# Expert products with tokens stationary on halves and quarters of the array, on one Trainium2 core

## The chip, the core and the metric

The program runs on one core of a Trainium2 (trn2) chip, in one launch. The time is that of the device in microseconds, taken as the median of several runs; the kernel before has a median of 1752.47 us over 3 runs (1751.86 to 1755.07). All data are float32. The engines are named as in the profile: PE is the matrix engine (PEld its weight load), DVE the vector engine, ACT the scalar engine, POOL GpSimd, SP the queue that issues the weight transfers.

## What is computed

One inference step of a two-layer backbone on 128 context tokens and 256 latent tokens (T = 384 tokens of width D = 1024). Each layer has a mixer and then a hierarchical mixture of experts; the change is in the experts alone. There are 16 experts in 4 groups; each token goes to two experts of its best group, so 768 (token, expert) pairs are spread over 16 experts:

```python
def hier_moe(h, w_grp, b_grp, w_exp, b_exp, w_gate, w_up, w_down):
    t = h.reshape(-1, D)
    grp_logits = (t @ w_grp + b_grp).astype(f32)
    g_top = jnp.argmax(grp_logits, axis=-1)
    ...
    top_v, top_i = lax.top_k(sel, TOP_K)
    wts = p_g * jax.nn.softmax(top_v, axis=-1)
    ...
    hid = jax.nn.silu(jnp.einsum('td,edf->tef', t, w_gate)) * jnp.einsum('td,edf->tef', t, w_up)
    hid = hid * gates[..., None].astype(hid.dtype)
    return jnp.einsum('tef,efd->td', hid, w_down).reshape(B, L, D)
```

An expert has gate and up weights of 1024 x 512 and down weights of 512 x 1024.

## The kernel before

The weights of the whole program are one stream of tiles of 1 MB (128 partitions x 2048 words), which SP loads in order into a ring of six slots. SP waits on the counter `w_used` before it overwrites a slot; PE waits for a slot's load with `tile_in`. An expert uses six tiles: four for gate and up, two for down, 6.29 MB together.

`moe_block` is called for each of the two layers. First the router (`route_pe`, `route_act`, `route_dve`) computes the logits, picks the experts, counts how many tokens each has and sorts the tokens by expert. If no expert has more than CAP = 96 tokens, the `gathered_*` functions run (they do in this case), otherwise the `general_*` ones. In the gathered path:

- Expert 0 runs on tokens that the router picked directly (FTOK), while POOL writes all token rows to DRAM in sorted order and reads them back. After expert 0, `turn_sorted` on PE transposes the sorted rows (6 transposes of the last two experts' selections, 48 of token blocks); ACT and DVE store them as TOK, with the 1024 features on the partitions (`sorted_stored`). ACT stores the selections first (L1450), and PE goes on after the second group of four transposes only when that is stored.
- Each expert takes a window of 96 columns of TOK (`first` is the expert's offset, loaded into a register of PE). Gate and up, L1406: a block of 128 x 128 weights is the stationary operand and the 96 tokens stream through it; for each of four `f` (128 hidden features) gate and up take 8 such products each, so 64 products. ACT takes the Silu of the gate (L1466), DVE multiplies it by the up part into HIDG (L1542), with hidden features on the partitions.
- Down, L1421: HIDG (128 hidden features x 96 tokens) is stationary and 512 columns of weights stream, 8 products. DVE copies the 96 rows out of the accumulation banks in two halves of 512 columns (L1554), and ACT sends the rows to DRAM (`rows`). ROWE has two buffers, used in turn by the two experts of a `pair`; the loop runs over pairs.
- The last two experts' rows are kept in ROWE. During the last expert POOL has gathered, for each token, its rows of the other experts; DVE weighs and adds them (`mix`, L1523 and L1524), PE transposes the sums (`turn_mixed`, L1363) and DVE adds them to the state XT (`add_mixed`, L1532). At the end PE multiplies the two kept experts' rows by their selections (L1439, L1440), and DVE adds those (L1567).

Each engine runs its own list in program order; the order is written by hand, and semaphores tie the lists together. In the profile one float32 product on PE is two LDWEIGHTS and two MATMULs ("passes"), so L1406 has 128 MATMULs for an expert and L1421 has 16; a transpose is one MATMUL.

Of the kernel before, what the change touches and what calls it, by code (L numbers as in the profile page):

```python
# [43 lines left out]
CAP = 96  # L44
ARENA = 30880
# [156 lines left out]
def build(nc, xT, cst, rcst, vec, sinkr, ckT, cv, zgla, zrwkv, wrt, brt, dec2, wa2, wstream,  # L202
# [12 lines left out]
    with ctx:  # L215
# [872 lines left out]
        def moe_block(l, at, end, squares):  # L1088
# [50 lines left out]
            SLG = area(o4 + 4 * CAP, 2 * CAP, b=2, s=CAP)  # L1139
# [12 lines left out]
            FTOK = ROWE[:, 0, 0:KC * CAP].rearrange("p (k s) -> p k s", k=KC)  # L1152
            assert o6 + 9 * CAP + 6 <= ARENA - T - 6
# [12 lines left out]
            (s_ga, s_hg, s_hd, s_tr, s_sgt, s_ou, s_ous, s_rout, s_y, *s_rin) = expert_sems = tuple(  # L1166
                lent(tag + n) for n in (
                    "turned_blocks_ready", "blocks_stored_by_act", "blocks_stored_by_dve",
# [54 lines left out]
            def route_act(act):  # L1223
# [12 lines left out]
                for x in range(3):  # L1236
                    at, n = SLOTS - KEPT * CAP + P * x, min(P, (KEPT + 1) * CAP + 1 - P * x)
                    act.dma_start(rows[at:at + n], ZROW[0:n]).then_inc(s_zr, 16)
# [10 lines left out]
                for j in range(2):  # L1249
                    act.wait_ge(s_tp, j + 1)  # L1250
                    act.activation(ROWE[:, 0, 4 * j * CAP:(4 * j + 4) * CAP], bank(2 + j, 4 * CAP), ACT.Copy).then_inc(s_tf, 1)
# [93 lines left out]
            with nc.Block() as block:  # L1345
# [5 lines left out]
                FINAL_BANKS = (6, 7, 0, 1, 4, 5, 2, 3)  # L1351
# [5 lines left out]
                def gathered_pe(pe):  # L1357
# [27 lines left out]
                    def pair(i, last=False, first_pair=False):  # L1385
                        def sorted_tokens(u):
                            first = pe.value_load(OFFI[0:1, bass.ds(i * 2 + u, 1)], min_val=0, max_val=SLOTS)
                            return lambda k: TOK[:, k, bass.ds(first, CAP)]

                        tokens_of = [lambda k: FTOK[:, k, :], None] if first_pair else [sorted_tokens(u) for u in range(2)]  # L1390
                        for u in range(2):
                            e = i * 2 + u
                            if first_pair and u == 1:
                                pe.wait_ge(s_sl, 1)
                                tokens_of[1] = sorted_tokens(1)
                                pe.wait_ge(s_hg, 6)
                                pe.wait_ge(s_hd, 6)
# [28 lines left out]
                            if first_pair and u == 0:  # L1426
                                turn_sorted()
# [1196 lines left out]
```

## Time and profile before

| what | value |
|---|---|
| median of 3 runs | 1752.47 us (1751.86 to 1755.07) |
| the profiled execution | 1752.56 us |
| its span in the trace | 1750.8 us |
| PE busy, share of the span | 1587.1 us, 91% |
| DVE, ACT, POOL busy | 582.4, 450.7, 264.9 us |
| gate and up products (L1406), PE busy, both layers | 462.1 us |
| down products (L1421), PE busy, both layers | 225.3 us |
| read from HBM | 304.35 MB |

The span is the time between the first and the last instruction of the trace; 1.76 us of the profiled execution lie outside it. The busy time of an engine counts each moment once, though its instructions overlap; a MATMUL's own duration (275 ns for L1406) is longer than the distance to the next, because they are pipelined. The distance between starts is what counts on PE.

### The profile page before, as it was taken

How to read it: one execution, taken by the hardware profiler on the slowest of the kernel's cores; microseconds unless marked ns; L12 is line 12 of the kernel's file. 1: busy time of each engine (PE TensorE's matmuls, PEld its weight loads, DVE VectorE, ACT ScalarE, POOL GpSimd, SP SyncE). 2: the span in 40 equal slices, each digit the busy share in tenths (PEclk: the TensorE clock that was granted, in tenths of full speed). 3: DMA queues.
4: the chain of work that ended last, by engine and by line, in shares of the span. 5: the costliest groups of instructions: out<-in, count | busy, mean ns of one | idle time of the engine just before them, and what ended most of it. 6: DMA issues, size and time to landing. Idle time of an engine off the chain costs nothing. (4 is left out here: it accounts for less than half of the span.)

```text
span 1750.8 us, 34888 instructions
## 1 busy us (share of the span) xinstructions
PE 1587.1 (91%) x14350; PEld 1167.9 (67%) x14351; DVE 582.4 (33%) x1456; ACT 450.7 (26%) x1044; POOL 264.9 (15%) x260
## 2 busy tenths in 40 slices
PE   3997968979999999959998899988878899999997
PEld 1554555557888888635557777777754787788884
DVE  2004663151111111540306766676633411111115
ACT  3014553131000000120135666565431200000001
POOL 0000040020000000010045555454400200000010
PEclk9998898989999999979999999898989999999999
DMA  9234638448888888712300000000023678888881
GB/s 389 101 111 157 279 141 355 176 176 330 311 311 313 320 322 319 309 49 96 108 13 5 6 6 4 6 6 5 6 88 120 267 283 321 320 320 311 324 340 79
DMA packets 54037, 328.33 MB, mean 188 GB/s; under 512 B 6646, under 2 KB 10038, under 8 KB 18712
## 3 DMA queue, kind: packets, MB, share of 16 engines
q1 hardware_dynamic: 43632, 290.07, 43.2%
q0 software_dynamic: 5184, 18.88, 2.8%
q10 hardware_dynamic: 5096, 17.58, 2.5%
q8 instruction: 95, 1.56, 0.4%
q14 instruction: 30, 0.25, 0.0%
HBM read 304.35 MB, written 22.16 MB: 186 GB/s over the span
## 5 line engine op out<-in xcount | busy, mean ns | idle before, releaser
L1406 PEld LDWEIGHTS ps<-arena,ring 128*128 128x128 f32 x4096 | 462.1, 192 | 18.0 <-issue 16.5
L1406 PE MATMUL ps<-arena,ring 128*128 (+1 forms) x4096 | 462.1, 275 | 3.0 <-DVE arena L1517 1.9
L1421 PE MATMUL ps<-ring,arena 128*96 128x512 f32 x512 | 225.3, 592 | 0.0
L296 PE MATMUL ps<-HT,ring 128*128 128x384 f32 x544 | 181.3, 497 | 14.2 <-PEq L365 8.2
L1466 ACT ACTIVATE arena<-ps 128x96 f32<-128x96 f32 x128 | 32.2, 251 | 613.3 <-PE ps L1406 608.7
L1542 DVE TENSOR_TENSOR arena<-arena,ps 128x96 f32<-128x96 f32 x128 | 32.6, 255 | 407.3 <-ACT arena L1466 407.3
L296 PEld LDWEIGHTS ps<-HT,ring 128*128 128x128 f32 x544 | 105.7, 195 | 89.6 <-issue 20.4
L1421 PEld LDWEIGHTS ps<-ring,arena 128*96 128x96 f32 x512 | 81.0, 163 | 118.2 <-issue 118.2
L1587 POOL DMA_INDIRECT arena<-moe_rows,arena x12 | 11.4, 952 | 610.6 <-DMA moe_rows<-arena 607.5
L296 PE MATMUL ps<-arena,ring 128*128 128x384 f32 x256 | 85.5, 498 | 18.9 <-DVEq L1988 18.9
L1554 DVE COPY arena<-ps 96x512 f32<-96x512 f32 x64 | 44.0, 687 | 172.1 <-PE ps L1421 171.6
L296 PEld LDWEIGHTS ps<-arena,ring 128*128 128x128 f32 x256 | 49.9, 195 | 54.5 <-DVEq L1988 19.5
L2393 PEld LDWEIGHTS ps<-ring 64*64 64x64 f32 x1536 | 52.9, 143 | 36.5 <-DVE ring L2250 17.6
L320 PE MATMUL ps<-ring,arena 128*32 128x256 f32 x768 | 53.9, 434 | 22.3 <-DMA ring<-wstream 13.1
L2393 PE MATMUL ps<-ring 64*64 64x32 f32 x1536 | 59.2, 228 | 13.0 <-DVE ring L2250 8.3
L2393 PE MATMUL ps<-ring,arena 64*64 64x32 f32 x1536 | 61.7, 232 | 2.4 <-DVE arena L2275 2.3
L2393 PEld LDWEIGHTS ps<-ring,arena 64*64 64x64 f32 x1536 | 55.5, 149 | 7.5 <-issue 4.3
L320 PEld LDWEIGHTS ps<-ring,arena 128*32 128x32 f32 x768 | 25.5, 122 | 46.5 <-DMA ring<-wstream 17.6
L1983 DVE SCALAR_TENSOR_TENSOR arena<-arena,vecs,HT 128x384 f32<-128x384 f32 x48 | 26.9, 631 | 78.7 <-PE ps L296 76.8
L2060 ACT ACTIVATE arena<-ps 128x384 f32<-128x384 f32 x35 | 17.2, 491 | 131.4 <-PE ps L296 87.7
L1879 POOL TENSOR_TENSOR arena<-arena 128x768 f32<-128x768 f32 x8 | 14.8, 1849 | 216.6 <-ACT arena L1860 216.6
L798 POOL COPY arena<-arena 64x256 f32<-64x256 f32 x24 | 11.9, 495 | 234.4 <-POOLq L606 232.9
(346 smaller groups left out, 2040.2 us busy)
## 6 DMA issues: line engine op xcount, KB each, us to landing
ring<-wstream SPq DMA_DIRECT2D x272, 1024.0 KB, 6.7
moe_rows<-arena ACTq DMA_DIRECT2D x28, 384.0 KB, 6.8
arena<-moe_tokens POOLq DMA_DIRECT2D x12, 512.0 KB, 7.9
moe_rows<-arena ACTq DMA_DIRECT2D x4, 512.0 KB
consts<-cst ACTq DMA_DIRECT2D x1, 1655.0 KB, 17.2
XT<-xT ACTq DMA_DIRECT2D x1, 1536.0 KB, 11.1
yT<-HT SPq DMA_DIRECT2D x3, 384.0 KB, 3.2
arena<-wa SPq DMA_DIRECT2D x1, 1024.0 KB, 5.2
```

Of the source, the lines that this page charges most:

```text
L296: mm = pe.matmul(bank(m % 8), w[:, k, m % 2 * P:m % 2 * P + P], rhs[:, k, :], start=k == 0, stop=k == KC - 1)
L320: mm = pe.matmul(bank(b, 256)[32 * g:32 * g + 32], SC[:, k, :], w[:, a, g, :], start=k == 0, stop=k == KC - 1)
L798: pool_g(pool.tensor_copy(ZVG[h, g, :, FIRST[s] + a], GVR[h, :, n]))
L1406: mm = pe.matmul(bank(f % 2, CAP, CAP * w), wt[:, k, f % 2 * P:f % 2 * P + P], tokens_of[u](k), start=k == 0, stop=k == KC - 1)
L1421: mm = pe.matmul(bank(4 + j, 512)[0:CAP], HIDG[:, f, :], wt[:, f, :], start=f == 0, stop=f == 3)
L1466: act.activation(SLG[:, f % 2, :], bank(f % 2, CAP), ACT.Silu).then_inc(s_silu, 1)
L1542: dve.tensor_tensor(HIDG[:, f, :], SLG[:, f % 2, :], bank(f % 2, CAP, CAP), ALU.mult).then_inc(s_hid, 1)
L1554: dve.tensor_copy(ROWE[0:CAP, u, 512 * j:512 * j + 512], bank(4 + j, 512)[0:CAP]).then_inc(s_ous, 1)
L1879: pool_o.inc(pool.tensor_tensor(dt(KDF), dt(KDF), kb, ALU.mult))
L1983: last = dve.scalar_tensor_tensor(out=XM[x % 2][:, k, :], in0=XX[:, k, :], scalar=V[:, V_MU + KC * mu + k:V_MU + KC * mu + k + 1], in1=HT[ ...
L2060: act.activation(dst, src, func).then_inc(s_pjc, 1)
L2393: mm = pe.matmul(bank(o, 32, 32 * n)[h], dn(left)[h, d, n], right[h, d, n], start=True, stop=True)
```

## The change

The roles of the operands in gate and up are exchanged: the tokens become the stationary operand and the weights stream. An expert's 96 tokens are split into MANY = 64 and FEW = 32. For each block of 128 input features (`k`), two products with the 64 tokens stand side by side on the two column halves of the array (gate on one, up on the other), each with 256 columns of weights streaming; then four products with the 32 tokens stand on the four column quarters, each with 128 columns streaming. The hidden rows then have tokens on the partitions; ACT and DVE make Silu and product there (HIDR), and PE turns them (`turn_hidden`, four transposes for each half of the hidden features) so that hidden features are on the partitions again; DVE stores them as HIDG. Down is split in the same way: for each `f`, two products with 64 tokens on the halves (512 columns each), four with 32 tokens on the quarters (256 columns each).

Around it: ACT copies the expert's window of TOK into a fixed place TOKE for the next expert (`tokens_in`), so PE loads no offset; PE itself counts the weight tiles as used; the loop is over experts, not pairs; ROWE's buffer 0 serves all experts but the last; ACT copies the 32-token rows out and DVE the 64-token rows; in the last expert `turn_mixed` and `add_mixed` stand at other places; the banks of the last products are taken in another order. The weight tiles are laid out on the host so that a tile holds four `k` of gate and up (or two `f` of down). The `general_*` path follows the new layout and isn't run here.

```diff
+MANY, FEW = 64, 32
+GU = 256 + 128
...
+            HIDR = area(o7, 2 * GU, h=2, c=GU)
+            TOKE = area(o7 + 2 * GU, KC * CAP, k=KC, s=CAP)
...
-                            for f in range(4):
-                                pe.wait_ge(s_hid, e * 4 + (f + 1))
-                                for w in range(2):
-                                    n = at + 2 * (f // 2) + w
-                                    if f % 2 == 0:
-                                        tile_in(pe, n, e)
-                                    wt = tile(n, k=KC, c=256)
-                                    for k in range(KC):
-                                        mm = pe.matmul(bank(f % 2, CAP, CAP * w), wt[:, k, f % 2 * P:f % 2 * P + P],
-                                                       tokens_of[u](k), start=k == 0, stop=k == KC - 1)
-                                mm.then_inc(s_gu, 1)
...
-                                for f in range(4):
-                                    if j == 0 and f == 3:
-                                        pe.wait_ge(s_hid, e * 4 + 6)
-                                    mm = pe.matmul(bank(4 + j, 512)[0:CAP], HIDG[:, f, :], wt[:, f, :],
-                                                   start=f == 0, stop=f == 3)
-                                mm.then_inc(s_ou, 1)
...
+                    def gate_up(e, h, half):
+                        tile_in(pe, at + 2 * h + half, e)
+                        w = tile(at + 2 * h + half, k=4, w=2, c=256)
+                        for kk in range(4):
+                            k = 4 * half + kk
+                            if (h, half, kk) == (1, 0, 3):
+                                pe.wait_ge(s_hid, e * 2 + 1)
+                            for x in range(2):
+                                pe.matmul(bank(h, 256)[HD * x:HD * x + HD], TOKE[:, k, 0:MANY], w[:, kk, x, :],
+                                          start=k == 0, stop=k == KC - 1)
+                            for x in range(4):
+                                mm = pe.matmul(bank(2 + h, P)[FEW * x:FEW * x + FEW], TOKE[:, k, MANY:CAP],
+                                               w[:, kk, x // 2, x % 2 * P:x % 2 * P + P], start=k == 0, stop=k == KC - 1)
+                        mm.then_inc(w_used, 1)
+
+                    def turn_hidden(h):
+                        for c in range(2):
+                            pe.transpose(bank(6 + c, MANY), HIDR[HD:P, h, P * c:P * c + P], ident[HD:P, HD:P])
+                            r = slice(HD + FEW * c, HD + FEW * c + FEW)
+                            mm = pe.transpose(bank(6 + c, FEW, MANY), HIDR[r, h, 256:GU], ident[r, r])
+                        mm.then_inc(s_tt, 1)
+
+                    def down(e, f):
+                        w = tile(at + 4 + f // 2, f=2, c=D)
+                        if f % 2 == 0:
+                            pe.wait_ge(s_tts, e * 2 + (f // 2 + 1))
+                            tile_in(pe, at + 4 + f // 2, e)
+                        for x in range(2):
+                            pe.matmul(bank(4, 512)[HD * x:HD * x + HD], HIDG[:, f, 0:MANY], w[:, f % 2, 512 * x:512 * x + 512],
+                                      start=f == 0, stop=f == 3)
+                        if f == 0:
+                            pe.wait_ge(s_hid, e * 2 + 2)
+                        for x in range(4):
+                            mm = pe.matmul(bank(5, 256)[FEW * x:FEW * x + FEW], HIDG[:, f, MANY:CAP],
+                                           w[:, f % 2, 256 * x:256 * x + 256], start=f == 0, stop=f == 3)
+                        if f % 2:
+                            mm.then_inc(w_used, 1)
...
+                        gate_up(e, 0, 0)
+                        gate_up(e, 0, 1)
+                        gate_up(e, 1, 0)
+                        turn_hidden(0)
+                        gate_up(e, 1, 1)
...
+                        down(e, 0)
+                        turn_hidden(1)
+                        down(e, 1)
+                        if last:
+                            turn_mixed(0)
+                        down(e, 2)
+                        down(e, 3)
+                        if last:
+                            turn_mixed(1)
+                            turn_mixed(2)
...
+                    def tokens_in(e):
+                        first = act.value_load(OFFI[0:1, bass.ds(e, 1)], min_val=0, max_val=SLOTS)
+                        act.activation(TOKE, TOK[:, :, bass.ds(first, CAP)], ACT.Copy).then_inc(s_tok, 1)
...
+                        for h in range(2):
+                            act.wait_ge(w_used, e * 6 + (at + 2 * h + 2))
+                            act.activation(HIDR[HD:P, h, 0:256], bank(h, 256)[0:HD], ACT.Silu)
+                            act.activation(HIDR[HD:P, h, 256:GU], bank(2 + h, P)[0:HD], ACT.Silu).then_inc(s_silu, 1)
+                        if more:
+                            tokens_in(e + 1)
...
+                        for x in range(4):
+                            last = act.activation(ROWE[MANY:CAP, kept, 256 * x:256 * x + 256],
+                                                  bank(5, 256)[FEW * x:FEW * x + FEW], ACT.Copy)
+                        last.then_inc(s_ousa, 1)
...
+                    expert(0, more=False)
+                    rows_out(0)
+                    sorted_stored()
+                    act.wait_ge(s_hg, 6)
+                    act.wait_ge(s_hd, 6)
+                    tokens_in(1)
...
+                            for b, x in ((h, HIDR[HD:P, h, 0:256]), (2 + h, HIDR[HD:P, h, 256:GU])):
+                                hid = dve.tensor_tensor(x, x, bank(b, GU - 256 if b > 1 else 256)[HD:P], ALU.mult)
+                            hid.then_inc(s_hid, 1)
+                            dve.wait_ge(s_tt, e * 2 + (h + 1))
+                            dve.tensor_copy(HIDG[:, 2 * h:2 * h + 2, :],
+                                            ps[:, 3072:4096].rearrange("p (f s) -> p f s", f=2)[:, :, 0:CAP]
+                                            ).then_inc(s_tts, 1)
...
+                        for x in range(2):
+                            copy = dve.tensor_copy(ROWE[0:MANY, kept, 512 * x:512 * x + 512], bank(4, 512)[HD * x:HD * x + HD])
+                        copy.then_inc(s_ous, 1)
+                        if last:
+                            add_mixed(1)
+                            add_mixed(2)
```

In PE's list before, the products of expert 0 of layer 0 stand in two long runs, then the transposes of `turn_sorted`; all of them use the whole width of the array. Names are line, operation, output from inputs, output shape, and how many stand in a row:

```order
L1406 MATMUL ps<-arena,ring 128x96 x64
L1421 MATMUL ps<-ring,arena 96x512 x8
L1370 MATMUL ps<-consts,arena 96x128 x6
L1382 MATMUL ps<-consts,arena 128x128 x48
```

In PE's list now, the end of an expert inside the loop (the last two `k` of its gate and up, then down) reads:

```order
L1398 MATMUL ps<-ring,arena 64x256 x2
L1401 MATMUL ps<-ring,arena 32x128 x4
L279 REGISTER_ALU
L1418 MATMUL ps<-ring,arena 64x512 x2
L1421 REGISTER_ALU
L1423 MATMUL ps<-ring,arena 32x256 x4
L1407 MATMUL ps<-consts,arena 128x64
L1409 MATMUL ps<-consts,arena 128x32
L1407 MATMUL ps<-consts,arena 128x64
L1409 MATMUL ps<-consts,arena 128x32
L1418 MATMUL ps<-ring,arena 64x512 x2
L1423 MATMUL ps<-ring,arena 32x256 x4
```

Where one shape stood 64 times and another 8 times, two products of one shape now alternate with four of another all the way through, 16 times in gate and up and 4 times in down, and each `turn_hidden` puts four transposes of two more shapes between them.

On ACT, expert 0 and what follows it stood so (L1466 is the Silu, L1450 the selections' store, L1454 the token blocks' store, L1478 the rows' transfer):

```order
L1466 ACTIVATE arena<-ps 128x96 x4
L1450 ACTIVATE arena<-ps 96x768
L1454 ACTIVATE arena<-ps 128x4x128 x6
L1478 ISA
L1478 DMA moe_rows<-arena 96x1024
```

and now (L1493 and L1494 Silu, L1501 the row copies, L1506 the offset's load, L1509 the transfer, L1478 and L1482 the two stores, L1488 `tokens_in`):

```order
L1494 ACTIVATE arena<-ps 64x128
L1501 ACTIVATE arena<-ps 32x256 x4
L1506 TENSOR_LOAD arena
L1506 ISA x2
L1509 ISA
L1509 DMA moe_rows<-arena 96x1024
L1478 ACTIVATE arena<-ps 96x768
L1482 ACTIVATE arena<-ps 128x4x128 x6
L1487 TENSOR_LOAD arena
L1487 ISA x2
L1488 ISA
L1488 ACTIVATE arena<-arena 128x768
```

The four row copies, an offset's load and the transfer now stand ahead of the selections' store, and the copy of the next expert's tokens behind the blocks.

## Rows read from the trace of the kernel before

**Rows 1.** Busy time by engine, experts of layer 0; columns named in the first line.
```profile
core 0: us, PE busy (x) PEld busy (x) DVE busy (x) ACT busy (x) POOL busy (x), PEclk, DMA share, GB/s
382.40:731.70 349.30, 347.38 (x2383) 278.84 (x2383) 56.83 (x140) 22.30 (x73) 9.99 (x14) 1.00 0.84 324
```

**Rows 2.** Timeline, one expert: start, duration, engine, line, operation, count.
```profile
474.43 14.43 PE L1406 MATMUL ps<-arena,ring 128*128 x128
...
488.69 7.03 PE L1421 MATMUL ps<-ring,arena 128*96 128x512 f32 x16
...
495.56 14.43 PE L1406 MATMUL ps<-arena,ring 128*128 x128
```

**Rows 3.** Timeline, PE: long runs on column halves (L545) and quarters (L320).
```profile
144.56 2.84 PE L545 MATMUL ps<-consts,arena 128*64 128x128 f32 x48 [0.92 <-PEq L448]
147.33 0.94 PE L549 MATMUL ps<-consts,arena 128*128 128x128 f32 x6
...
207.05 3.66 PE L320 MATMUL ps<-ring,arena 128*32 128x256 f32 x64
210.64 0.48 PE L631 MATMUL ps<-arena 64*128 64x128 f32 x2
```

**Rows 4.** Timeline, PE: short runs between products of another shape.
```profile
194.63 0.43 PE L653 MATMUL ps<-arena 128*64 128x128 f32 x2
195.00 0.48 PE L631 MATMUL ps<-arena 64*128 64x128 f32 x2
...
944.22 0.66 PE L2382 MATMUL ps<-consts,ring 128*128 128x128 f32 x4
944.80 0.92 PE L2421 MATMUL ps<-ring,arena 32*32 32x32 f32 x48
...
366.45 0.36 PE L1204 MATMUL ps<-consts,arena 20*128 20x20 f32 x3
366.74 0.44 PE L1198 MATMUL ps<-consts,HT 128*128 128x128 f32 x2
```

**Rows 5.** The page's groups: ACT and DVE operations by size; mean ns after "busy".
```profile
L1466 ACT ACTIVATE arena<-ps 128x96 f32<-128x96 f32 x128 | 32.2, 251 | 613.3 <-PE ps L1406 608.7
L1542 DVE TENSOR_TENSOR arena<-arena,ps 128x96 f32<-128x96 f32 x128 | 32.6, 255 | 407.3 <-ACT arena L1466 407.3
L1554 DVE COPY arena<-ps 96x512 f32<-96x512 f32 x64 | 44.0, 687 | 172.1 <-PE ps L1421 171.6
L2060 ACT ACTIVATE arena<-ps 128x384 f32<-128x384 f32 x35 | 17.2, 491 | 131.4 <-PE ps L296 87.7
```

**Rows 6.** The stretch with most DMA in layer 0, columns as in Rows 1.
```profile
385.00:413.00 28.00, 26.95 (x195) 22.22 (x195) 6.54 (x12) 6.59 (x12) 3.22 (x6) 1.00 0.92 368
```

**Rows 7.** Timeline after expert 0 of layer 0: transposes, stores, expert 1.
```profile
404.29 5.71 PE L1382 MATMUL ps<-consts,arena 128*128 128x128 f32 x48
404.49 0.81 ACT L1450 ACTIVATE arena<-ps 96x768 f32<-96x768 f32 x1 [7.27 <-PE ps L1370]
...
409.82 0.35 ACTq L1478 DMA_DIRECT2D moe_rows<-arena  x1
410.04 0.69 DVE L1517 COPY arena<-ps 128x512 f32<-128x512 f32 x1 [0.18 <-PE ps L1382]
...
410.93 14.53 PE L1406 MATMUL ps<-arena,ring 128*128 x128 [0.93 <-DVE arena L1517]
```

**Rows 8.** Timeline, the last expert of layer 0 and what follows it.
```profile
706.90 14.43 PE L1406 MATMUL ps<-arena,ring 128*128 x128
...
714.67 0.75 DVE L1523 TENSOR_SCALAR arena<-arena 128x1024 f32<-128x1024 f32 x1
715.45 1.28 DVE L1524 SCALAR_TENSOR_TENSOR arena<-arena 128x1024 f32<-128x1024 f32 x1
...
724.55 2.16 DVE L1532 SCALAR_TENSOR_TENSOR XT<-ps,mod,XT 128x128 f32<-128x128 f32 x8
...
731.68 0.88 PE L1439 MATMUL ps<-arena 96*128 96x384 f32 x2 [0.87 <-DVE arena L1554]
```

More of the change, by code:

```diff
@@ new lines, in expert @@
+                    def expert(e, last=False):
+                        first = isinstance(e, int) and e == 0
+                        if not first:
+                            pe.wait_ge(s_tok, e)
+                        gate_up(e, 0, 0)
[3 more added lines that the diff above has]
+                        gate_up(e, 1, 1)
+                        if not first:
+                            pe.wait_ge(s_ous, e)
+                            pe.wait_ge(s_ousa, e)
+                        down(e, 0)
[8 more added lines that the diff above has]
+                            turn_mixed(2)
@@ L1434, in gathered_pe @@
+                    pe.wait_ge(s_tf, 2)
+                    pe.wait_ge(s_sl, 1)
+                    expert(0)
+                    turn_sorted()
+                    with pe.Fori(1, NE - KEPT) as e:
+                        expert(e)
+                    expert(NE - 2)
+                    expert(NE - 1, last=True)
                     pe.wait_ge(s_gh, 1)
-                    pe.wait_ge(s_ous, 2 * NE + 2)
+                    pe.wait_ge(s_ous, NE)
+                    pe.wait_ge(s_ousa, NE)
                     for n, b in enumerate(FINAL_BANKS):
-                        if b in (2, 3):
+                        if b == 6:
+                            pe.wait_ge(s_t0a, 2)
+                        if b == 2:
@@ new lines, in rows_out @@
+                    def rows_out(e):
+                        first = act.value_load(OFFI[0:1, bass.ds(e, 1)], min_val=0, max_val=SLOTS)
+                        act.wait_ge(s_ous, e + 1)
+                        act.wait_ge(s_ousa, e + 1)
+                        act.dma_start(rows[bass.ds(first, CAP), :], ROWE[0:CAP, 0, :]).then_inc(s_rout, 16)
+                    expert(0, more=False)
+                    rows_out(0)
+                    sorted_stored()
+                    act.wait_ge(s_hg, 6)
@@ L1485, in gathered_dve @@
+                    act.wait_ge(s_hd, 6)
+                    tokens_in(1)
+                    with act.Fori(1, NE - KEPT) as e:
+                        expert(e)
+                        rows_out(e)
+                    expert(NE - 2)
+                    expert(NE - 1, kept=1, more=False)
                 def gathered_dve(dve):
```

158 lines of the change are left out of this document (48 added, 110 removed).

## The prediction, made before the changed kernel ran

> **What bounds the kernel now.** I read the view by stretches first. Over the experts of layer 0 PE is busy 347.38 of 349.30 us at a granted clock of 1.00 (2.4 GHz), DVE, ACT and POOL a sixth of that or less [rows 1]; layer 1 repeats it. So in the experts time is what PE's list takes, and a microsecond there is a microsecond of the kernel. Then the timeline of one expert: gate and up run from 474.43 to 488.69, down from there to 495.56, when the next expert's first product starts [rows 2]. That is 14.26 + 6.87 = 21.13 us with nothing between, and there are 32 experts: 676 us of the span. Weights are no bound: an expert's 6.29 MB of weights and 0.39 MB of rows in 21.13 us are 316 GB/s, and the busiest stretch moved 368 [rows 6].
>
> A pass of down streams 512 columns in 6.87/16 = 0.429 us, or 0.84 ns a column [rows 2]; 256 columns take 0.215 us, 128 take 0.107. A pass of gate and up takes 14.26/128 = 0.111 us for only 96 columns: there the 128 columns of weights to be loaded set the pace, and that is what the change is after.
>
> **What the cut array gives.** L545 has two column halves: 48 passes of 128 columns end after 147.33 - 144.56 = 2.77 us, where one by one they would take 5.15 and two at a time 24 x 0.107 = 2.58. L320 has four quarters, each with weights of its own streaming: 64 passes of 256 columns in 3.59 us, 13.8 one by one, 16 x 0.215 = 3.44 four at a time [rows 3]. So halves and quarters do run at once, with stationary loads hidden. By streaming alone a `k` of gate and up would cost 2 x 0.215 (halves) + 2 x 0.107 (quarters) = 0.645 us, 10.3 us for 16, and an `f` of down 2 x 0.429 + 2 x 0.215 = 1.29, 5.2 us for four: 15.5 against 21.13.
>
> **What changing the cut costs.** Those runs are long. The change alternates: halves, quarters, halves, quarters. Short runs show the price. L653 has two passes of 128 columns on a half between products of other shapes: 0.37 us from its start to the next shape's, 0.155 more than its streaming. L2382 has four passes of the full width, 0.58 us, 0.15 more [rows 4]. The long runs carry the same once: 2.77 - 2.58 = 0.19 and 3.59 - 3.44 = 0.15 [rows 3]. So each run of one shape between others pays 0.15 to 0.19 us on PE, whatever shapes meet. I take 0.155 for halves (L653 has as many passes) and 0.15 for quarters.
>
> **Gate and up.** Per `k`: halves 0.43 + 0.155 = 0.585, quarters 0.215 + 0.15 = 0.365, together 0.95 us; 16 of them 15.2 us, where now 14.26 are spent. With 0.12 to 0.19 for a change it is 14.2 to 16.4.
>
> **Down.** Per `f`: 0.858 + 0.155 and 0.43 + 0.15, together 1.59; four are 6.4 us against 6.87 (6.1 to 6.7).
>
> **Turning the hidden rows.** Eight transposes an expert, alternating between 64 and 32 rows, so each changes the shape. The nearest row is L1204: three transposes of 20 rows, 0.29 us from start to the next shape [rows 4], 0.10 each with the change shared. One alone lies between that and 0.25 (64 columns streaming, 0.054, plus 0.19); I take 0.18, so 1.45 us (0.8 to 2.0). All on PE, nothing covers it.
>
> **New waits on PE.** Within down's first `f` PE waits (`s_hid`) until the second half's Silu and product are done. ACT: 251 ns for 96 columns, 491 for 384, so 0.83 ns a column, 0.385 + 0.28 for 256 and 128. DVE: 255 for 96, 687 for 512, so 0.42 + 0.29 [rows 5]. With 0.4 for the last pass's end (275 ns) and the hand-overs that is 1.78 us after gate and up's last pass starts; PE has 0.2 to change shape and 1.0 of halves to do meanwhile. It stands 0.55 us (0.2 to 0.9), and all of PE's list stands behind it. The wait for the first half's hidden rows comes after three `k`, 2.8 us later, and is covered; so are the turned rows' copies (DVE, behind 1.6 us of down), the next tokens' copy on ACT (behind down's 6.4 us) and the row copies (`s_ous`, `s_ousa`: a whole gate and up later). If that cover went, the row copies on ACT, 4 x 0.385, would be the largest. Counting tiles as used on PE frees slots some 0.3 us earlier; worth nothing, since PE doesn't wait for weights.
>
> An expert: 15.2 + 6.4 + 1.45 + 0.55 = **23.6 us**, 2.45 more than now; 32 of them 78 us.
>
> **Once a layer.** After expert 0 the selections' store now ends at 404.49 + 0.81 = 405.30, just when PE needs it (eight of L1382's transposes after 404.29, at 0.119 each, is 405.24) [rows 7]. Ahead of it ACT gets four copies (1.54 us), an offset's load and a transfer (0.35); part falls in the 0.7 us before L1382; I take 1.4 us of waiting on PE, and the twelve stores follow behind it. Then expert 1 starts 0.2 us after DVE's last store (410.73, 410.93); now an offset's load and a copy of 768 columns (0.81, as L1450) come between: 1.25 more. Together 2.65 (1 to 4). In the last expert PE reaches the last products 24.78 us after the start, 3.65 more than a plain expert [rows 8]; with the new places DVE has two mixes (0.75 + 1.28 each), one `add_mixed` (2.16) and two row copies to do after the second turn, 8 us, where PE's own work ends after 4.5: about as late, 0.3 more (-1 to 2). Two layers: 6 us (0 to 12).
>
> **Sum.** The profiled execution took 1752.56 us, 1.76 outside the span, and stands at the median (1752.47). 1752.6 + 78 + 6 = **1836 us**, 4.8% slower.
>
> **Rivals.**
> *Faster: the changes of shape are hidden.* If PE overlapped them, an expert would take 15.5 + 0.4 + 0.55 = 16.5 us on PE, and then the weights decide: 6.68 MB at 368 GB/s are 18.2 us. 32 x (18.2 - 21.13) + 6 = -88: 1665 us. For it: runs on halves and quarters reach full overlap [rows 3]. Against: every short run in rows 4 pays. The Trainium skill's table of speedups on the same page ("Overview", "Theoretical Speedup": up to 2 times at 64, up to 4 times at 32) would give this case. Its section "Tiling Modes" says against that table that a change of the tiling mode, not just of the tile, drains the engine; it names no price, and the rows have one. Chance 5%.
> *Half price.* If what counts is only the waiting for the last pass and not the unhidden loads, some 0.08 a change: gate and up 0.805 x 16 = 12.9, down 1.45 x 4 = 5.8, turning 1.0, waiting 0.7: 20.4 us, -24 + 6: 1735 us. From 0.09 a change on, the kernel gets slower: the streaming alone with turning and waiting is 16.5 us an expert, and it changes shape 48 times. Against it, no row under 0.15 except the shared 0.10. Chance 5%; that it lands within 0.2% of now 3%, between that and 1790 4%.
> *The halves don't overlap.* L545 streams one tile through both halves; should two different streams on halves go one after the other, `k` costs 0.86 + 0.155 + 0.365 = 1.38 and `f` 1.72 + 0.155 + 0.58 = 2.45: 34 us an expert, 2160 us. Against: L320's quarters have four streams. Chance 2%.
>
> **How the numbers follow.** The forecast case has 81%. Its bounds (an expert 22.35 to 24.75 us, as not all terms err the same way; 0 to 12 us for the layers' ends) reach from 1791 to 1880; 1790 to 1880 holds 80%, the rest of it above. Chances: faster by over 0.2% 10%, within 0.2% (about what a measurement of this kernel can tell from no change) 3%, slower 87%.
>
> **What would show it.** In the profile of the changed kernel: starts of successive L1398 groups 0.95 us apart, L1418 groups 1.59; gate and up 15.2 us plus a turn; a gap ahead of the first L1423 of each expert; expert starts 23.6 us apart; PE still the bound, with DMA share near 0.75 instead of 0.84; the clock still 1.00. If L1398 groups come 0.7 us apart, the price of a change is wrong and the weights will be waited for. If expert starts are right and the time isn't, look after expert 0 and at the last products. A granted clock under 1.00 in the experts would make all of it too low.

## The result, and the profile after

The changed kernel takes **1828.60 us** (median of 4 runs, 1828.00 to 1829.11) against 1752.16 us (4 runs): ratio 1.0431, 95% interval 1.0417 to 1.0446, slower. The prediction was 1836 us. The profiled execution has a span of 1826.4 us, 75.6 more than before. All of that lies in the two layers' expert stages: from the first product of expert 0 to the first of the last products it is 386.97 us in layer 0 where it was 349.30 [rows 1], and 387.2 in layer 1 where it was 349.3.

The view by stretches of the changed kernel, the answer to [rows 1]: us, busy us (instructions) of PE, PEld, DVE, ACT and POOL, granted clock, DMA share, GB/s.

```profile
382.58:769.55 386.97, 377.56 (x4046) 139.73 (x4047) 67.99 (x156) 60.38 (x152) 9.99 (x14) 1.00 0.81 293
```

PE is still the bound. The stationary loads take half the time (PEld 139.73 us for 278.84), and the stage is longer all the same.

One expert in the timeline, the answer to [rows 2] (start, us, engine, line, operation, count, idle time ahead and what ended it):

```profile
464.00 0.65 PE L1398 MATMUL ps<-ring,arena 128*64 128x256 f32 x4
464.58 0.43 PE L1401 MATMUL ps<-ring,arena 128*32 128x128 f32 x8
464.94 0.65 PE L1398 MATMUL ps<-ring,arena 128*64 128x256 f32 x4
...
475.27 0.27 PE L1407 MATMUL ps<-consts,arena 64*128 64x64 f32 x1
...
476.02 0.65 PE L1398 MATMUL ps<-ring,arena 128*64 128x256 f32 x4
...
479.78 1.08 PE L1418 MATMUL ps<-ring,arena 128*64 128x512 f32 x4
479.92 0.38 ACT L1493 ACTIVATE arena<-ps 64x256 f32<-64x256 f32 x1 [7.73 <-PE ps L1401]
...
480.20 0.26 ACT L1494 ACTIVATE arena<-ps 64x128 f32<-64x128 f32 x1
480.49 0.63 DVE L1577 TENSOR_TENSOR arena<-arena,ps 64x256 f32<-64x256 f32 x2 [4.00 <-ACT arena L1494]
...
481.18 0.64 PE L1423 MATMUL ps<-ring,arena 128*32 128x256 f32 x8 [0.32 <-DVE arena L1577]
...
482.50 1.08 PE L1418 MATMUL ps<-ring,arena 128*64 128x512 f32 x4
...
484.07 1.08 PE L1418 MATMUL ps<-ring,arena 128*64 128x512 f32 x4
...
487.23 0.65 PE L1398 MATMUL ps<-ring,arena 128*64 128x256 f32 x4
```

Read the starts, not the durations. A `k` takes 464.94 - 464.00 = 0.94 us, of which the halves hold PE for 0.58 until the quarters start; an `f` of down takes 484.07 - 482.50 = 1.57; a turn takes 0.75. The first `f` has a gap ahead of its quarters, ended by DVE's product. From 464.00 to 487.23 the expert takes 23.23 us, against 21.13.

PE's groups over both layers, with what ended the idle time ahead of them:

```profile
L1398 PE MATMUL ps<-ring,arena 128*64 128x256 f32 x2048 | 336.2, 407 | 6.3 <-ACT arena L1488 5.2 <-ACT arena L1255 1.2
L1418 PE MATMUL ps<-ring,arena 128*64 128x512 f32 x512 | 138.1, 618 | 0.0
L1423 PE MATMUL ps<-ring,arena 128*32 128x256 f32 x1024 | 81.8, 391 | 10.1 <-DVE arena L1577 10.1
```

Besides the gap in down there are only the wait for expert 1's tokens (L1398 behind L1488), one from the router (L1255), and the selections' store, below.

The head of the layer, after expert 0, the answer to [rows 7], and then the granted clock in the 4 us from expert 1's start:

```profile
405.81 0.86 PE L1375 MATMUL ps<-consts,arena 128*96 128x128 f32 x6
405.94 1.54 ACT L1501 ACTIVATE arena<-ps 32x256 f32<-32x256 f32 x4 [6.91 <-PE ps L1423]
...
408.12 0.81 ACT L1478 ACTIVATE arena<-ps 96x768 f32<-96x768 f32 x1 [0.64 <-ACT arena L1501]
409.07 4.56 PE L1387 MATMUL ps<-consts,arena 128*128 128x128 f32 x40 [1.52 <-ACT arena L1478]
...
415.09 0.85 ACT L1488 ACTIVATE arena<-arena 128x768 f32 x1 [1.27 <-DVE arena L1553]
416.08 0.65 PE L1398 MATMUL ps<-ring,arena 128*64 128x256 f32 x4 [2.45 <-ACT arena L1488]
...
417.10 1.12 PE L1398 MATMUL ps<-ring,arena 128*64 128x256 f32 x4
...
420.36 0.65 PE L1398 MATMUL ps<-ring,arena 128*64 128x256 f32 x4
```

```profile
416.00:420.00 4.00, 3.92 (x32) 1.36 (x36) 0.00 (x0) 0.00 (x0) 0.00 (x0) 0.61 0.02 4
```

PE waits twice, 1.52 us for the selections' store and 2.45 for expert 1's tokens. Something that no step of the prediction held follows: the granted clock is 0.61 from 416 to 420 us, a mix of the two levels (1.00 and 0.50), and the first three `k` take 420.36 - 416.08 = 4.28 us, not 2.82. Layer 1 has the same waits (1.53 and 2.72 us) and the same 4.28 us behind them.

**Where the 75.6 us went.** 32 experts by 2.10 are 67.2. From expert 0's end to expert 1's start it is 10.27 us (layer 1: 10.54), where it was 7.30: 6.2 for both layers. The lower clock behind it costs 1.46 a layer, 2.9. The last expert takes 26.76 us to the last products (24.78 before, [rows 8]), 3.53 over a plain one, which is 0.1 less than before. Together 76.1. The 0.5 over the measured 75.6 is there since the first two experts of a layer had taken 21.23 us before, not 21.13.

### The profile page after: what moved, and what is told of

It is laid out like the page before. It is cut to its first block and busy times, and to the rows that moved or that the text cites. A ratio compares the mean times of both kernels' runs of the same rounds, so it can differ in the third digit from the quotient of the medians.

```text
span 1826.4 us, 41121 instructions
## 1 busy us (share of the span) xinstructions
PE 1645.4 (90%) x17678; PEld 888.8 (49%) x17678; DVE 613.3 (34%) x1520; ACT 526.5 (29%) x1202; POOL 265.1 (15%) x260
## 3 DMA queue, kind: packets, MB, share of 16 engines
q8 instruction: 96, 1.57, 0.4%
## 5 line engine op out<-in xcount | busy, mean ns | idle before, releaser
L1398 PE MATMUL ps<-ring,arena 128*64 128x256 f32 x2048 | 336.2, 407 | 6.3 <-ACT arena L1488 5.2
L1401 PE MATMUL ps<-ring,arena 128*32 128x128 f32 x4096 | 219.2, 286 | 0.0
L1401 PEld LDWEIGHTS ps<-ring,arena 128*32 128x32 f32 x4096 | 81.0, 108 | 198.5 <-issue 198.5
L1577 DVE TENSOR_TENSOR arena<-arena,ps 64x256 f32<-64x256 f32 (+1 forms) x128 | 40.6, 357 | 344.7 <-ACT arena L1494 344.7
L1398 PEld LDWEIGHTS ps<-ring,arena 128*64 128x64 f32 x2048 | 101.9, 135 | 109.7 <-issue 106.9
L1493 ACT ACTIVATE arena<-ps 64x256 f32<-64x256 f32 x64 | 24.1, 377 | 443.1 <-PE ps L1401 443.1
L1418 PE MATMUL ps<-ring,arena 128*64 128x512 f32 x512 | 138.1, 618 | 0.0
L1501 ACT ACTIVATE arena<-ps 32x256 f32<-32x256 f32 x128 | 48.0, 375 | 198.0 <-PE ps L1423 196.9
L1423 PE MATMUL ps<-ring,arena 128*32 128x256 f32 x1024 | 81.8, 391 | 10.1 <-DVE arena L1577 10.1
L1592 DVE COPY arena<-ps 64x512 f32<-64x512 f32 x64 | 44.0, 688 | 135.4 <-PE ps L1423 134.7
L322 PE MATMUL ps<-ring,arena 128*32 128x256 f32 x768 | 55.3, 442 | 23.8 <-DMA ring<-wstream 14.6
L1423 PEld LDWEIGHTS ps<-ring,arena 128*32 128x32 f32 x1024 | 20.1, 108 | 116.2 <-issue 77.9
L298 PEld LDWEIGHTS ps<-arena,ring 128*128 128x128 f32 x256 | 49.8, 195 | 54.5 <-DVEq L2026 19.5
```

Source lines behind the costliest of these rows:

```text
L298: mm = pe.matmul(bank(m % 8), w[:, k, m % 2 * P:m % 2 * P + P], rhs[:, k, :], start=k == 0, stop=k == KC - 1)
L322: mm = pe.matmul(bank(b, 256)[32 * g:32 * g + 32], SC[:, k, :], w[:, a, g, :], start=k == 0, stop=k == KC - 1)
L1398: pe.matmul(bank(h, 256)[HD * x:HD * x + HD], TOKE[:, k, 0:MANY], w[:, kk, x, :], start=k == 0, stop=k == KC - 1)
L1401: mm = pe.matmul(bank(2 + h, P)[FEW * x:FEW * x + FEW], TOKE[:, k, MANY:CAP], w[:, kk, x // 2, x % 2 * P:x % 2 * P + P], start=k == 0, sto ...
L1418: pe.matmul(bank(4, 512)[HD * x:HD * x + HD], HIDG[:, f, 0:MANY], w[:, f % 2, 512 * x:512 * x + 512], start=f == 0, stop=f == 3)
L1423: mm = pe.matmul(bank(5, 256)[FEW * x:FEW * x + FEW], HIDG[:, f, MANY:CAP], w[:, f % 2, 256 * x:256 * x + 256], start=f == 0, stop=f == 3)
```

## The experiments

The cut is how a product divides the array: the whole width, column halves, column quarters, or 64 or 32 rows for the transposes. Products with one cut behind each other on PE are called a run in this section. **Theory:** PE pays some 0.15 us each time the cut changes; an expert has 48 such runs. **Rivals:** products on halves or quarters cost more by themselves; it is the change of width, bank or stationary rows that costs; or the weights' transfers set the time.

### Four `k` at a time

```diff
-for kk in range(4):
-    k = 4 * half + kk
...
+for g in range(0, 4, 4):
+    for kk in range(g, g + 4):
+        k = 4 * half + kk
...
+        for x in range(2):
+            pe.matmul(bank(h, 256)[HD * x:HD * x + HD], TOKE[:, k, 0:MANY], w[:, kk, x, :],
+                      start=k == 0, stop=k == KC - 1)
+    for kk in range(g, g + 4):
+        k = 4 * half + kk
+        for x in range(4):
+            mm = pe.matmul(bank(2 + h, P)[FEW * x:FEW * x + FEW], TOKE[:, k, MANY:CAP],
...
```

> The new kernel with gate and up in another order and nothing else: of each tile's four k, first the halves of all four, then the quarters of all four. The same products, operands and banks; per expert 8 runs of one shape in place of 32 in gate and up. My theory (each run of one shape between others pays 0.155 or 0.15 us on PE): 12 changes between halves and quarters, 24 runs, fall away an expert, 24 x 0.15 = 3.7 us, so an expert takes 23.23 - 3.7 = 19.5 us and the kernel 1828.6 - 32 x 3.7 = 1711 us (1700 to 1730); the halves of four k start some 1.87 us apart from the quarters' start, four times 0.43 and one change. If instead passes on a quarter or a half are slow by themselves (their loads, their streams), nothing falls away: 1828 us. If the weights' transfers set the time, nothing either.

Measured: 1732.97 us, ratio 0.9878 (0.9862 to 0.9895) to the kernel before, just above the range that was expected. The timeline of this kernel (L1399 the halves, L1404 the quarters):

```profile
458.93 1.95 PE L1399 MATMUL ps<-ring,arena 128*64 128x256 f32 x16
...
478.79 1.95 PE L1399 MATMUL ps<-ring,arena 128*64 128x256 f32 x16
480.67 1.08 PE L1404 MATMUL ps<-ring,arena 128*32 128x128 f32 x32
481.68 1.95 PE L1399 MATMUL ps<-ring,arena 128*64 128x256 f32 x16
```

16 passes on halves hold PE for 480.67 - 478.79 = 1.88 us, 8 pairs of 0.215 plus 0.16; 32 on quarters for 1.01, 8 fours of 0.107 plus 0.15. So the price is paid once a run, however long the run, and passes within a run cost their streaming alone. The expert takes 19.86 us, 3.37 less: 0.14 for each of 24 runs. The products alone are not dear; that rival falls, and so does the third, since an expert takes less time with the same weights to bring. The span is 96.9 us under the changed kernel's, where 32 x 3.37 would be 108: expert 0 is now over before the sorted rows have come back from memory. The group of the sorted rows' transposes says so, with 7.4 us of waiting behind transfers (both layers together) that the changed kernel doesn't have:

```profile
L1387 PE MATMUL ps<-consts,arena 128*128 128x128 f32 x96 | 13.8, 300 | 10.4 <-DMA arena<-moe_tokens 7.4 <-ACT arena L1481 3.0
```

With the clock, which fell behind these waits, that is 6 us a layer given back: 15.3 and 15.5 us from expert 0's end to expert 1's start (10.27 and 10.54 in the changed kernel), and 1.2 us more behind it.

### Two `k` at a time

The same edit in steps of two (`range(0, 4, 2)`, `range(g, g + 2)`).

> As the run before it, but two k at a time: 16 runs of one shape an expert in gate and up in place of 32. My theory: 16 x 0.15 = 2.4 us an expert, 1828.6 - 32 x 2.4 = 1751 us (1743 to 1762), the kernel before again within 0.5%; two thirds of what four at a time gives. If the price isn't paid by change but by product: 1828 us.

Measured: 1765.56 us, ratio 1.0062 (1.0045 to 1.0079). Expert 0 takes 20.92 us, 2.31 less by 16 runs fewer: 0.144 each, so the gain goes with the number of runs. The time is 15 us over what was expected, and above its range: 11 for the same waiting at the head (7.5 us behind transfers, both layers) and its clock, 3 since an expert gave 2.31 us and not 2.4.

### Gate and up on quarters alone

```diff
-for x in range(2):
-    pe.matmul(bank(h, 256)[HD * x:HD * x + HD], TOKE[:, k, 0:MANY], w[:, kk, x, :],
-              start=k == 0, stop=k == KC - 1)
+for x in range(4):
+    pe.matmul(bank(h, 256)[FEW * x:FEW * x + FEW], TOKE[:, k, FEW * (x % 2):FEW * (x % 2) + FEW],
+              w[:, kk, x // 2, :], start=k == 0, stop=k == KC - 1)
```

> In gate and up each product of 64 tokens on a half is made by two of 32 tokens on quarters, into the same rows of the same banks; the order of k stays, 64 and 32 tokens still alternate. The same columns stream (four passes of 256 at a time, twice: 0.43 us a k), but there is no change between halves and quarters left within gate and up, while stationary loads go from 4 to 8 for this part of a k. My theory (it is the change of the array's cut that costs): 32 x 0.15 = 4.7 us an expert less on PE, 18.5 us, close to the 18.2 that the weights need at 368 GB/s; 1828.6 - 32 x 4.7 = 1678 us (1670 to 1705). If it is the change of the product's width or of the bank that costs (256 columns and 128, banks 0 and 2), the time stays at 1828 us; if more and smaller passes cost, it is above 1828 us.

Measured: 1708.69 us, ratio 0.9743 (0.9716 to 0.9770). Its timeline:

```profile
467.28 0.61 PE L1398 MATMUL ps<-ring,arena 128*32 128x256 f32 x8
...
467.93 0.61 PE L1398 MATMUL ps<-ring,arena 128*32 128x256 f32 x8
```

A `k` takes 467.93 - 467.28 = 0.65 us where it took 0.94. The order, the widths, the banks and the time of streaming are those of the changed kernel (twice the passes of 256 columns, four at a time for two), and more stationary blocks are loaded; what goes is the change of the cut. 0.65 is the bare streaming (0.43 + 0.215). This settles it against width, bank and loads: **it is the change of the cut that costs, 0.145 us each time**, and without it 256 and 128 columns alternate at no price. A plain expert takes 18.75 us, 4.48 less, as expected within 5%. The time is 31 us over what I expected, though, and above the range. An expert gave 4.48 us for 4.7, 7 us in all; the sorted rows' transposes now take 6 to 7 us more a layer, waiting for transfers; the clock is low for longer behind that, 1.2 us a layer; and the stage between the layers is 3 us longer.

### Down on quarters too

The same edit in `down`, for its 64 tokens.

> As the run before it, and down's 64 tokens on quarters too: within an expert the cut changes only around the turned rows. My theory: PE's list of an expert is 23.23 - 4.7 - 1.2 = 17.3 us, and now PE no longer sets the time: the weights do, 18.2 us an expert at 368 GB/s; 1828.6 - 32 x 5.0 = 1668 us (1640 to 1695), with idle time of PE at the start of tiles, ended by SP's transfers, and a DMA share over 0.9 in the experts. If PE's changes aren't the price: 1828 us. If the weights come faster than 368 GB/s, down to 1640 us.

Measured: 1688.80 us, ratio 0.9621 (0.9587 to 0.9655). The time lies in the range, but not for the reason given: a plain expert starts 18.01 us after the one before, close to the 18.2 that the weights were to set, and yet it isn't the weights. Most experts of layer 0 in one stretch:

```profile
420.00:680.00 260.00, 253.44 (x4756) 152.88 (x4752) 47.70 (x114) 48.52 (x128) 5.72 (x6) 0.99 0.93 364
```

and two of its groups:

```profile
L1423 PE MATMUL ps<-ring,arena 128*32 128x256 f32 x1024 | 79.5, 382 | 15.0 <-DVE arena L1577 15.0
L1387 PE MATMUL ps<-consts,arena 128*128 128x128 f32 x96 | 17.5, 349 | 12.2 <-DMA arena<-moe_tokens 9.2 <-ACT arena L1478 3.0
```

In the experts PE waits for no tile of weights; its waits are for the second half's hidden rows (0.47 an expert) and, once a layer, for the sorted rows, whose transposes end 7 to 8 us later after their start than in the changed kernel. So 368 GB/s was not what the transfers can give at most [rows 6]: the last two kernels below moved 387 and 402 in the experts.

### The transposes in another order

```diff
 for c in range(2):
     pe.transpose(bank(6 + c, MANY), HIDR[HD:P, h, P * c:P * c + P], ident[HD:P, HD:P])
+for c in range(2):
     r = slice(HD + FEW * c, HD + FEW * c + FEW)
     mm = pe.transpose(bank(6 + c, FEW, MANY), HIDR[r, h, 256:GU], ident[r, r])
```

> The new kernel with only the turned rows in another order: both transposes of 64 rows, then both of 32, in place of 64, 32, 64, 32. Two changes fewer in a turn, four an expert. A turn of four takes 0.75 us now. If the price of 0.15 us is paid by change here too: some 0.5 us a turn, 0.5 us less an expert, 1829 - 16 = 1813 us (1809 to 1818). If each transpose costs its 0.17 to 0.20 us whatever stands beside it (its stationary rows' load and one pass, not hidden): 1829 us, 0.75 us a turn.

Measured: 1811.11 us, ratio 1.0323 (1.0299 to 1.0347), where the changed kernel has 1.0431; the time is as expected. A turn in its timeline:

```profile
473.11 0.34 PE L1407 MATMUL ps<-consts,arena 64*128 64x64 f32 x2
473.38 0.25 PE L1410 MATMUL ps<-consts,arena 32*128 32x32 f32 x2
473.55 0.65 PE L1398 MATMUL ps<-ring,arena 128*64 128x256 f32 x4
```

A turn takes 473.55 - 473.11 = 0.44 us and not 0.75: 0.31 for two changes fewer. The second transpose of a size costs next to nothing, so most of the 0.17 to 0.20 of each was the change here too.

### The head of the layer in another order

On ACT and DVE, the selections' store, the stores of the turned rows and the copy of expert 1's tokens come ahead of expert 0's row copies and transfer; the offset is loaded ahead of the wait. `expert` calls `between` ahead of the row copies. ACT's part:

```diff
-expert(0, more=False)
+def head():
+    sorted_stored()
+    tokens_in(1, stored=True)
+
+expert(0, more=False, between=head)
 rows_out(0)
-sorted_stored()
-act.wait_ge(s_hg, 6)
-act.wait_ge(s_hd, 6)
-tokens_in(1)
```

> The new kernel with the head of a layer in another order on ACT and DVE: the selections' store, the twelve stores of turned rows and the copy of expert 1's tokens come ahead of expert 0's row copies and transfer, and the offset's load ahead of the wait for the stores. My theory: the new 3 us of PE's wait a layer (1.5 before the third block of turned rows, 2.45 before expert 1) come from ACT's four row copies and the transfer ahead of the store, and from the token copy; the first goes (1.3 us), of the second the offset's load (0.2 to 0.6); and if PE's granted clock then stays at 1.00 (it stands at 0.61 from 416 to 420 us now, after the wait) another 1.5: 1829 - 2 x (1.5 to 3.4) = 1822 to 1826 us. Rival: the rows' loads (they land until about 411 us) end last and take the place of the wait: 1828 us.

Measured: 1821.19 us, ratio 1.0380 (1.0355 to 1.0405).

Its timeline at the head of layer 0, and the granted clock behind it:

```profile
404.95 0.86 PE L1375 MATMUL ps<-consts,arena 128*96 128x128 f32 x6
...
405.65 5.71 PE L1387 MATMUL ps<-consts,arena 128*128 128x128 f32 x48
413.26 0.65 PE L1398 MATMUL ps<-ring,arena 128*64 128x256 f32 x4 [1.90 <-ACT arena L1491]
```

```profile
416.00:420.00 4.00, 4.00 (x58) 1.59 (x52) 0.00 (x0) 0.00 (x0) 0.00 (x0) 1.00 0.61 186
```

All 48 transposes run through without a wait, expert 1 starts 413.26 - 404.95 = 8.31 us after expert 0's end (10.27), and the granted clock stays at 1.00 behind a wait of 1.90 us. With 1.46 for the clock that is 3.4 us in layer 0 and 3.7 in layer 1, the upper end of what was expected or a little over it; the time is 0.8 us under its range. The rows' loads did not take the wait's place here.

### Work in the wait

Twenty transposes of a constant block behind the turned rows, into a bank that nobody reads.

```diff
     mm.then_inc(s_ga, 1)
+for x in range(20):
+    pe.transpose(bank(0, P), ident, ident)
```

> The new kernel with 20 transposes of a constant block more on PE, into a bank that nobody reads, behind the turned rows and ahead of expert 1, where PE waits 2.45 us: 20 x 0.11 = 2.3 us of work in the wait. My theory: the slow first k's of expert 1 (4.28 us for three, where three take 2.82) are the lower granted clock, and it falls because PE stood still; with the added work the granted clock is 1.00 from 416 to 420 us, expert 1's first three k take 2.82 us and the span is 2 x 1.46 = 2.9 us shorter. If the slow start has another cause (operands, transfers), it stays at 4.28 us.

One profiled execution, 1833.37 us. Its timeline, and then two stretches:

```profile
412.92 2.35 PE L1390 MATMUL ps<-consts 128*128 128x128 f32 x20
415.53 0.65 PE L1400 MATMUL ps<-ring,arena 128*64 128x256 f32 x4 [0.26 <-ACT arena L1490]
416.47 0.65 PE L1400 MATMUL ps<-ring,arena 128*64 128x256 f32 x4
```

```profile
416.00:420.00 4.00, 4.00 (x55) 1.56 (x56) 0.00 (x0) 0.00 (x0) 0.00 (x0) 1.00 0.00 0
967.54:1067.54 100.00, 90.04 (x1644) 73.97 (x1641) 62.94 (x147) 54.18 (x122) 46.72 (x40) 0.85 0.02 5
```

Expert 1 begins no earlier behind the rows' last transposes, but its `k` take 0.94 us from the first on and the granted clock is 1.00: the slow start was the clock, and PE's standing still had brought it down. From expert 1's start to the last products it is 352.01 us, 353.47 without the added work. But the span is 1831.5 us, 5.1 longer, not 2.9 shorter. The last row tells where: a stretch of the second layer's mixer, 200 us behind the experts, whose code is the same. Its granted clock is 0.85 here; the changed kernel has 0.98 in the same stretch:

```profile
969.55:1069.55 100.00, 88.75 (x1891) 73.48 (x1888) 70.82 (x163) 59.71 (x133) 54.12 (x47) 0.98 0.02 5
```

Layer 1's experts start 652.6 us after layer 0's end, not 644.0. The mixer's part of the time moves by some 8.5 us with no edit in it. In both kernels the granted clock first falls some 192 us behind layer 0's last products. In the changed kernel it is back at 1.00 from 969 us on; here it is 1.00 from 967 to 971 us and then 0.50 from 975 to 991. What decides on the second fall stays open: the code there is the same in either.

### All on quarters, with the waits of the expert and the head taken out

The edits of down and gate and up on quarters, of the transposes and of the head together, and down's first products in an order that has work while the second half's hidden rows are made: `f0` of 64 tokens, `f0` and `f1` of 32, the second turn, `f1` of 64, then as before.

```diff
-down(e, 0)
+many(e, 0)
+few(e, 0)
+pe.wait_ge(s_hid, e * 2 + 2)
+few(e, 1)
 turn_hidden(1)
-down(e, 1)
+many(e, 1).then_inc(w_used, 1)
...
```

> All products on quarters (as in the run that had 18.0 us an expert), the 64-row transposes ahead of the 32-row ones, down in the order f0 of 64 tokens, f0 and f1 of 32 tokens, turned rows, f1 of 64 tokens, then as before, so that PE need not stand for the second half's hidden rows (0.5 us an expert), and the head of the layer in the other order. My theory: PE's list 18.0 - 0.5 (turn) - 0.5 (wait) = 17.0 us an expert, but then the weights set the time: 6.68 MB at 364 to 390 GB/s are 17.1 to 18.3 us. So 1689 - 32 x (0 to 0.9) - 0 to 5 = 1655 to 1689 us, likeliest 1670. If the weights already set the time: 1685 to 1689 us, with PE idle behind transfers.

Measured: 1658.62 us, ratio 0.9441 (0.9395 to 0.9487). In the diff `many` and `few` are down's products of 64 and of 32 tokens. A plain expert takes 16.97 us, and the wait in down is gone (1.2 us over both layers, where all on quarters had 15.0). (Moving that wait alone, in the changed kernel, was not tried.) By stretches:

```profile
408.00:412.00 4.00, 1.97 (x8) 1.57 (x8) 0.56 (x1) 0.60 (x1) 0.00 (x0) 0.50 0.88 357
412.00:416.00 4.00, 3.68 (x16) 3.28 (x16) 0.92 (x3) 1.20 (x2) 0.00 (x0) 0.50 0.03 10
...
420.00:660.00 240.00, 239.47 (x4652) 143.53 (x4648) 47.03 (x112) 47.99 (x126) 5.72 (x6) 1.00 0.98 387
```

In the experts PE is busy 239.47 of 240 us, with the transfers at 0.98: the time is in the expected range, but the weights don't set it, as I had expected them to. What is lost is at the two ends. At the head it is 17.4 us from expert 0's end to expert 1's start: to 412 us the transfers are full or nearly so (weights for expert 1 beside the sorted rows that PE waits for); then the ring is full and they stand still, while PE, behind its waits, works at the lower level (0.50). The other end, in layer 0's last expert, is shown with the next kernel.

### The sorted rows ahead of the weights

```diff
 route_sp(sp)
+for b in range(6):
+    sp.wait_ge(s_rin[b], 16)
 stream(sp, end)
```

> The last kernel (all on quarters, turned rows and down in the other order, the other head) and one thing more: SP issues the weights of expert 1 and later only when the six loads of the gathered rows have landed. In that kernel the head takes 17.4 us from expert 0's end to expert 1's first product, where PE needs some 8: the rows' loads share the transfers with weights (DMA share 1.0 to 412 us), and then the transfers stand still from 412 to 420 us, the ring being full, while PE runs at half its clock. My theory: with the rows first they are in before expert 0 ends, the head takes 8 to 10 us at a granted clock of 1.00, 7 to 9 us less a layer: 1659 - 2 x 8 = 1643 us (1638 to 1650). Rival: the weights, held back by some 10 us, are then late through expert 1 and 2, and PE waits there as long: 1655 to 1662 us.

Measured: **1634.11 us**, ratio 0.9330 (0.9303 to 0.9357) to the kernel before, the best of all. By stretches:

```profile
400.00:404.00 4.00, 3.88 (x36) 3.67 (x35) 1.73 (x3) 2.50 (x4) 0.00 (x0) 1.00 0.42 136
404.00:408.00 4.00, 2.23 (x21) 1.99 (x19) 3.44 (x6) 2.65 (x4) 0.00 (x0) 1.00 1.01 426
...
420.00:660.00 240.00, 239.44 (x4624) 142.78 (x4620) 49.93 (x117) 48.40 (x128) 5.71 (x6) 1.00 1.00 402
875.74:975.74 100.00, 89.32 (x1921) 74.04 (x1920) 70.89 (x162) 61.44 (x136) 52.64 (x46) 0.98 0.02 5
```

The last row is the mixer's stretch. The head takes 8.32 us at a granted clock of 1.00, 9.1 less (layer 1: 9.7), as expected. PE has no wait for the held-back weights (expert 1 takes 0.5 us more than a plain one, 0.7 in layer 1; the trace names no transfer there); the transfers now move 402 GB/s. The time is 9 us under what was expected, and under its range. The other 8 of the 26.9 us between the two profiled spans are not this edit's: they are the mixer's stretch again, 0.98 here and 0.82 in the kernel ahead of it:

```profile
885.33:985.33 100.00, 91.02 (x1640) 75.64 (x1638) 60.24 (x143) 52.02 (x120) 46.64 (x40) 0.82 0.02 5
```

One loss is left that the faster experts have uncovered. In layer 0's last expert PE waits for the third of the sums that DVE makes of the gathered rows, and DVE waits for those rows from memory:

```profile
669.65 0.76 DVE L1573 TENSOR_SCALAR arena<-arena 128x1024 f32<-128x1024 f32 x1 [5.42 <-DMA arena<-moe_rows,arena]
674.00 1.94 PE L1370 MATMUL ps<-consts,arena 128*128 128x128 f32 x8 [8.51 <-DVEq L1585]
```

That expert takes 29.6 us to the last products, layer 1's 21.8. The kernel ahead of this one has the same wait, 7.47 us, and the changed kernel none. Taking it away was not tried.

## Why the prediction was right

**The bound: right.** PE, before and after; 377.56 of 386.97 us. The DMA share fell less than I named, to 0.81 over the layer and not to 0.75.

**The price of a change: right.** 0.155 and 0.15 us from [rows 3] and [rows 4]; measured 0.16 and 0.15 over the streaming of a run, and 0.14 to 0.155 as what falls away with a run. The short runs were the rows that decided the sign: from the long runs alone the streaming was plain, and an expert of 16.5 us would have come out. The Trainium skill has a rule for it, "TensorEngine Tiling (Array Packing)", "Tiling Modes": changing the tiling mode drains the engine; it gives no price. The trace agrees in so far as each change has a price, for the cuts by columns and by rows that this kernel has, 0.14 to 0.16 us; that it is a drain which takes this time no run here shows. The up to 4 times of the same Trainium skill page's "Theoretical Speedup", for 32, is reached where the quarters stay: 0.65 us a `k`, four passes at a time (0.645).

**Gate and up, down: right, 1% over.** 0.94 us a `k` for 0.95, so 15.03 us for 15.2; 1.57 to 1.58 an `f` for 1.59, 6.3 us for 6.4. **Turning:** 1.50 for 1.45, taken between two bounds; most of what a transpose takes is its change, not its streaming.

**The new wait: right in place, 0.16 us too long.** 0.39 us for 0.55: the quarters would have started 1.01 us after 479.78, and started at 481.18. I had added the durations of ACT's two Silu (0.665 us) and of DVE's two products (0.71); in pairs behind each other they take 480.46 - 479.92 = 0.54 and 0.63, 0.2 less, which is what I was over. The covers that I named held: L1418 and L1423 have no other releaser.

**The expert: 23.23 us for 23.6.** 32 x 0.37 = 12 us is more than the 7.4 that the forecast was over. Part of it was taken back by the next term, which was too small, so the total came out nearer than its terms.

**Once a layer: the waits right, one thing missing.** 1.52 and 2.45 us of waiting, 3.0 to 3.2 more a layer for 2.65; the last expert 0.1 less for 0.3 more. Missing was what the wait does to the clock: 1.46 us a layer. I had asked whether the clock stays at 1.00 in the experts, not what a wait of PE does to the `k` behind it. Together 9 us for 6.

**The rivals.** The faster one needed changes that cost nothing, and the runs show what they cost. Its time was also wrong: with the changes gone the weights came at up to 402 GB/s, so that the bound of 18.2 us an expert did not exist (16.97 was reached). A rate read in a stretch where PE sets the pace bounds the transfers from below, not from above. Half the price is out, with 0.14 to 0.16 us measured and not 0.08. Halves that don't overlap are out too: 16 passes of 256 columns took 1.88 us on halves, where one by one they would stream for 3.44. (That rival's 34 us an expert make some 2170 us, not the 2160 given.)

## What to carry to other kernels

Count the runs of products with one cut of the array, not the products: a run of four passes of 256 columns on halves paid a third of its streaming again for the change, and doing all products on the smaller cut, at the same streaming, gave back 0.29 us of 0.94. When a stage gets faster, look at what it had covered: here the sorted rows' return from memory, whose place in the transfers then decided another 9 us a layer, and in the last expert the gathered rows. Compare stages, not only totals, where a granted clock can differ in a stage that no edit touches.

## What the runs showed of the chip that was not expected

- Behind two waits of PE, 1.52 and 2.45 us with 4.56 us of transposes between them, the next three `k` ran in part at the lower clock level (granted 0.61 over 4 us), 1.46 us lost a layer. With one wait of 1.90 us, or with work in place of the second wait, the granted clock stayed at 1.00.
- The same 100 us of the second layer's mixer had a granted clock of 0.98 in seven of the eleven profiled executions (the kernel before, the changed one and the last one among them), 0.93 in one, and 0.82 to 0.85 in three, where the stage between the layers is 8 to 10 us longer. Runs of one kernel lie as far apart (1649.22 to 1665.16 us for the last kernel but one, 1632.93 to 1644.14 for the last, against 1828.00 to 1829.11 for the changed one), so kernels whose times differ by less than this have to be compared stage by stage. The cause is open.
- Two 32-row transposes behind each other took 0.17 us together, two 64-row ones 0.27 (a turn of four in 0.44 us); alternating they cost 0.17 to 0.20 each.
- Transfers moved 402 GB/s over 240 us, with PE busy 239.44 of them.
